# Late modulation of the first block: VectorE adds up the weight rows as scaled additions, TensorE only adds over partitions

### Which function is being tuned?

```python
c_act = jax.nn.silu(c)
mod = c_act @ w_mod[i] + b_mod[i]
sh_m, sc_m, gt_m, sh_f, sc_f, gt_f = [t[:, None, :] for t in jnp.split(mod, N_MOD, axis=-1)]
u = modulate(rmsnorm(h, norm_mix_g[i]), sh_m, sc_m)
...                                     # y: gated DeltaNet of u
h = h + gt_m * y
h = h + gt_f * ec_moe(modulate(rmsnorm(h, norm_ffn_g[i]), sh_f, sc_f), ...)
```

### What was edited?

The eight products of a job are gone. VectorE multiplies the first 128 rows of the piece by their column of silu(c) and adds the other seven times 128 rows as scaled additions, each behind the one before. The sums have two buffers. TensorE then adds over the partitions with a column of ones and turns them into columns, for job n-18 in step n and for the last two in the steps behind it. The ring slot of a late load is released by VectorE's last addition.

```diff
--- before.py
+++ after.py
@@ -377,11 +377,10 @@
         n = self.TILES * P
         self.w = dram["w_mod"][0].rearrange("(k p) n -> p k n", p=P)[:, :, 2 * D:]
         self.ring = m.sb("late_mod_ring", [P, 2, KC, n])
-        self.sums = m.sb("late_mod_sums", [P, n])
-        self.ps = ps[:, 0:n]
+        self.sums = m.sb("late_mod_sums", [P, 2, n])
         self.columns = ps[:, n:n + 2 * 4 * KC].rearrange("p (c v) -> p c v", v=2)
         self.slot = [m.sem(f"late_mod_loaded{i}") for i in range(2)]
-        self.summed, self.moved, self.turned = (m.sem(f"late_mod_{x}") for x in ("summed", "moved", "turned"))
+        self.added, self.summed, self.turned = (m.sem(f"late_mod_{x}") for x in ("added", "summed", "turned"))
 
     def load(self, sp, i):
         if i >= 2:
@@ -389,33 +388,31 @@
         n = self.TILES * P
         sp.dma_start(self.ring[:, i % 2], self.w[:, :, i * n:(i + 1) * n]).then_inc(self.slot[i % 2], 16)
 
-    def sum_on_tensor(self, pe, i):
-        pe.wait_ge(self.slot[i % 2], 16 * (i // 2 + 1))
-        for j in range(KC // GROUPS):
-            for g in range(GROUPS):
-                k = j * GROUPS + g
-                last = self.nc.tensor.matmul(self.ps[g * GW:(g + 1) * GW], self.per["silu_c"][:, k, :], self.ring[:, i % 2, k, :],
-                                             start=(j == 0), stop=(j == KC // GROUPS - 1))
-        last.then_inc(self.summed, 1)
+    def sum_on_vector(self, dve, i):
+        dve.wait_ge(self.slot[i % 2], 16 * (i // 2 + 1))
+        if i >= 2:
+            dve.wait_ge(self.turned, i - 1)
+        total, c = self.sums[:, i % 2], self.per["silu_c"]
+        ins = self.nc.vector.tensor_scalar(total, self.ring[:, i % 2, 0], c[:, 0, 0:1], None, ALU.mult)
+        for k in range(1, KC):
+            ins.then_inc(self.added, 1)
+            dve.wait_ge(self.added, i * (KC - 1) + k)
+            ins = self.nc.vector.scalar_tensor_tensor(out=total, in0=self.ring[:, i % 2, k], scalar=c[:, k, 0:1], in1=total,
+                                                      op0=ALU.mult, op1=ALU.add)
+        ins.then_inc(self.summed, 1)
 
     def turn_on_tensor(self, pe, i):
-        pe.wait_ge(self.moved, i + 1)
+        pe.wait_ge(self.summed, i + 1)
         for b in range(self.TILES):
-            last = self.nc.tensor.matmul(self.columns[:, i * self.TILES + b], self.sums[:, b * P:(b + 1) * P],
-                                         self.per["group_sum"][:, :], start=True, stop=True)
+            last = self.nc.tensor.matmul(self.columns[:, i * self.TILES + b], self.sums[:, i % 2, b * P:(b + 1) * P],
+                                         self.per["ones"][:, 0:2], start=True, stop=True)
         last.then_inc(self.turned, 1)
-
-    def move_on_vector(self, dve, i):
-        dve.wait_ge(self.summed, i + 1)
-        self.nc.vector.tensor_copy(self.sums[:, :], self.ps).then_inc(self.moved, 1)
 
     def finish_on_vector(self, dve):
         per = self.per
         at = per["vector_at"]["b_mod"] + 2 * KC
         dve.wait_ge(self.turned, self.JOBS)
-        for v in range(2):
-            self.nc.vector.tensor_tensor(per["modT"][:, v, 2 * KC:6 * KC], self.columns[:, :, v],
-                                         per["cols"][:, at:at + 4 * KC], ALU.add).then_inc(self.moved, 1)
+        self.nc.vector.tensor_tensor(per["modT"][:, 0, 2 * KC:6 * KC], self.columns[:, :, 0], per["cols"][:, at:at + 4 * KC], ALU.add)
 
 
 class ProjectionPieces:
@@ -644,10 +641,10 @@
                     job = n - LATE_FIRST
                     if job == 0:
                         pe.wait_ge(ctx_moved, 2 * HEADS)
-                    if 1 <= job <= late.JOBS:
+                    if 2 <= job <= late.JOBS:
+                        late.turn_on_tensor(pe, job - 2)
+                    if job == late.JOBS:
                         late.turn_on_tensor(pe, job - 1)
-                    if 0 <= job < late.JOBS:
-                        late.sum_on_tensor(pe, job)
 
             @block.scalar
             def _(act):
@@ -795,7 +792,7 @@
                         dve.wait_ge(g_exp, 1)
                         nc.vector.tensor_scalar(tok[:, :, Q_NEXP, :], tok[:, :, Q_EXP, :], -1.0, None, ALU.mult)
                     if 0 <= n - LATE_FIRST < late.JOBS:
-                        late.move_on_vector(dve, n - LATE_FIRST)
+                        late.sum_on_vector(dve, n - LATE_FIRST)
                     if n in LENGTHS_AT:
                         batch = LENGTHS_AT[n]
                         dve.wait_ge(rooted, batch + 1)
```

### What did one profiled run look like?

How to read it: one execution, slowest core, us unless ns; L and a number is a source line. 1 busy time by engine, 2 the same in 40 slices (tenths; PEclk the granted TensorE clock), 3 DMA queues, 4 the chain that set the end, 5 groups by cost and what they waited for, 6 DMA issues and landing times. The chain is left out here.

```text
span 2424.3 us, 31378 instructions
## 1 busy us (share of the span) xinstructions
PE 2232.2 (92%) x12076; PEld 1487.7 (61%) x12076; DVE 1031.2 (43%) x1839; ACT 624.6 (26%) x1304; POOL 236.5 (10%) x285
## 2 busy tenths in 40 slices
PE   3999999889897999999999999997999989999999
PEld 2788678689874434343434343433777778787777
DVE  3579635646653121111111111103764665665555
ACT  4343225343431111010101010100343341323421
POOL 4323246600010000000000000000000000000000
PEclk8999999899997999999999999999999999999999
DMA  6114666654447999999999999997421104332131
GB/s 239 53 52 141 216 208 235 170 152 120 147 149 320 426 427 426 427 428 427 428 428 427 428 428 427 428 427 296 144 85 52 53 35 174 111 104 70 36 139 52
DMA packets 197871, 577.88 MB, mean 238 GB/s; under 512 B 65944, under 2 KB 100737, under 8 KB 147713
## 3 DMA queue, kind: packets, MB, share of 16 engines
q1 hardware_dynamic: 189592, 563.13, 60.0%
q0 software_dynamic: 2496, 8.40, 1.1%
q10 hardware_dynamic: 5673, 4.83, 0.6%
HBM read 543.81 MB, written 32.51 MB: 238 GB/s over the span
## 5 line engine op out<-in xcount | busy, mean ns | idle before, releaser
L1833 PE MATMUL ps_gate_up<-expert_ring,pair_columns 128*64 128x512 f32 x1024 | 457.4, 600 | 42.9 <-DMA expert_ring<-in_moe_w_up_dram 35.6
L1834 PE MATMUL ps_gate_up<-expert_ring,pair_columns 128*64 128x512 f32 x1024 | 458.4, 601 | 0.0
L1833 PEld LDWEIGHTS ps_gate_up<-expert_ring,pair_columns 128*64 128x64 f32 x1024 | 136.3, 138 | 324.1 <-issue 321.6
L120 PE MATMUL second_bank<-stream_high,columns_high 128*128 128x512 f32 x640 | 262.7, 410 | 10.4 <-PEq L92 6.3
L122 PE MATMUL second_bank<-stream_high,columns_low 128*128 128x512 f32 x640 | 253.6, 396 | 0.0
L121 PE MATMUL second_bank<-stream_low,columns_high 128*128 128x512 f32 x640 | 253.3, 396 | 0.0
L2139 DVE TENSOR_TENSOR hidden_tokens<-silu_gate,ps_gate_up 64x512 f32<-64x512 f32 x64 | 42.3, 691 | 493.0 <-ACT silu_gate L2020 492.5
L1820 PE MATMUL ps_down<-expert_ring,hidden_columns 128*64 128x512 f32 x512 | 226.6, 595 | 0.0
L1821 PE MATMUL ps_down<-expert_ring,hidden_columns 128*64 128x512 f32 x512 | 226.6, 595 | 0.0
L120 PEld LDWEIGHTS second_bank<-stream_high,columns_high 128*128 128x128 f32 x640 | 123.1, 192 | 41.9 <-issue 15.3
L1820 PEld LDWEIGHTS ps_down<-expert_ring,hidden_columns 128*64 128x64 f32 x512 | 67.5, 137 | 130.1 <-issue 126.0
(11 more groups left out here) (532 smaller groups left out, 3789.1 us busy)
## 6 DMA issues: line engine op xcount, KB each, us to landing
expert_ring<-in_moe_w_gate_dram SPq DMA_DIRECT2D x128, 1024.0 KB, 25.8
expert_ring<-in_moe_w_up_dram SPq DMA_DIRECT2D x128, 1024.0 KB, 26.3
expert_ring<-in_moe_w_down_dram SPq DMA_DIRECT2D x128, 1024.0 KB, 25.8
win_ring<-in_gdn_w_in_dram SPq DMA_DIRECT2D x16, 1024.0 KB, 8.0
late_mod_ring<-in_w_mod_dram SPq DMA_DIRECT2D x16, 1024.0 KB, 5.5
stream_raw<-in_w_in_even_dram SPq DMA_DIRECT2D x16, 1024.0 KB, 5.5
stream_raw<-in_w_in_odd_dram SPq DMA_DIRECT2D x16, 1024.0 KB, 5.2
stream_raw<-in_w_ple_gate_dram SPq DMA_DIRECT2D x8, 1024.0 KB, 10.3
```

Of the source, the lines that this page charges most:

```text
L120: nc.tensor.matmul(out, sh, mh, start=start, stop=False)
L1833: mm(psA[LO, c], xe[:, e, k], ex.gate_up[s0][:, j, cols], start=(k == 0), stop=(k == KC - 1))
L1834: last = mm(psA[HI, c], xe[:, e, k], ex.gate_up[s1][:, j, cols], start=(k == 0), stop=(k == KC - 1))
```

### What were the times without the change?

| | us |
|---|---|
| time, median of 3 (range) | 2422.94 (2420.47 to 2424.94) |
| the profiled execution's own time | 2426.08 |
| its span | 2424.3 |
| busy TensorE, VectorE, ScalarE, GpSimd | 2232.2 (92%), 1031.2 (43%), 624.6 (26%), 236.5 (10%) |
| first late sum, last late column product, first work of the next stage | 227.9, 356.8, 360.4 |
| VectorE busy in 240 to 270, 270 to 300, 300 to 330, 330 to 360 | 22.43, 19.73, 10.42, 6.78 |

### Faster or slower?

Run time went up by 1.2%.

The changed kernel takes 2451.15 us, the median of four runs (2447.74 to 2453.36), against 2423.35 us for the kernel before, also of four (2420.47 to 2424.94). The ratio is 1.0115, with a 95% interval of 1.0097 to 1.0132: 27.8 us slower. The forecast was slower, 2432 us within 2420 to 2442. The direction held and the size did not.

A forecast was written before the change was run, and what follows sets the result against it. The prediction took TensorE to bound the kernel where the change acts; 9 to 10 us up to the z steps, nothing net there and 2 us at the end were stated as +10 us, 2433; it predicted 2432 us, 8 in 10 within 2420 to 2442.

The forecast's parts named there:

- TensorE loses 1.0 us in each of 16 steps, 16 us at best: On TensorE, the products of each job, 1.07 us, go away: about 1.0 us in each of 16 steps, 16 at best.
- A job costs VectorE 4.0 us: On VectorE, eight operations of 256 columns replace one copy per job: 0.45 to 0.5 us each, with contention 4.0 us.
- In a q step VectorE needs 9 to 10.5 us, more than the step of 8.3 to 9: On VectorE in q steps, convolution, copies, scalings and the job take 9 to 10.5 us, longer than the step.
- The 1.06 us for a convolution addition: On VectorE in a q step, each of four convolution additions was taken at 1.06 us on average.
- There are 4.6 us of slack for the next weight piece, and the lateness is carried forward: TensorE waits at steps 20, 22, 24 and 26, and the z steps start 9 to 10 us late: Weight piece issued behind job 1's sum, some 11 us later, against 4.6 us slack; z steps start 9 to 10 us later.
- In the z steps VectorE has room, and the later load only eats the gain: In the z steps VectorE has room, but the load goes 3 us later, which eats the gain.
- The last sum adds 2 us at the end: At the end, the last sum, 4 us on VectorE, stands behind the last product and adds 2 us.
- TensorE's speed was taken as given: On TensorE, the removed products were counted at 1.07 us per job; no term for a change of clock.
- The way in which the forecast could have ended on the other side, 2409 us: If loads have more slack, TensorE keeps up to 14 of 16 us: 2409 us; faster by over 0.2%: chance 0.10.

### Why was the prediction right in direction and too small?

The main cause of the 27.8 us is the seven scaled additions per job on VectorE. With them left out and nothing else changed the kernel took 2431.7 us against 2425.5 for the kernel before, so they carry 21.6 of the 27.8 us. They make VectorE's step longer than TensorE's: from the sum of step 16 to that of step 23 VectorE took 11.0 us a step where the steps of the kernel before took 8.7, and its last convolution ended at 311.2 us instead of 295.6. The second cause is a ring through the weight loads: the last addition of a job lets SyncE issue the next weight piece, and the piece, by way of ScalarE's rounding and TensorE, is what a later convolution and sum wait for. With SyncE's late loads moved one pair of steps back in its order, and all additions kept, the kernel took 2442.0 us, so the ring costs 11 us. With both away it took 2411.3 us, 14.3 us faster than before. The two do not add up: with the ring cut the additions cost 30.8 us (16.5 plus 14.3), since then they hold back a kernel that would be faster than before. By the intervals of the ratios each of these differences holds to some 5 or 6 us.

The forecast went through these steps.

- **TensorE loses 1.0 us in each of 16 steps, 16 us at best.** Right. With the additions left out and the ring cut, 14.3 us of it came out as time.

- **A job costs VectorE 4.0 us.** Right when it runs alone: 0.35 us and 3.61 us, a start to start of 3.9 us. One addition of 256 columns is 0.485 us long by the median, and the next starts 0.52 us after it. Over all 16 jobs the mean was 4.4 us, and beside GpSimd the seven additions took up to 8.76 us:

```profile
361.63 8.76 DVE L400 SCALAR_TENSOR_TENSOR late_mod_sums<-late_mod_ring,silu_c,late_mod_sums 128x256 f32<-128x256 f32 x7
```

```profile
362.73 2.62 POOL L526 TENSOR_TENSOR w_in_low<-win_ring,w_in_high 128x1024 fp32r<-128x1024 f32 x1 [11.57 <-ACT w_in_high L656]
...
366.60 2.45 POOL L526 TENSOR_TENSOR w_in_low<-win_ring,w_in_high 128x1024 fp32r<-128x1024 f32 x1
```

The extra 5.15 us match the 5.07 us of the two GpSimd subtractions. The page "SBUF — State Buffer" of the Trainium skill, section "SBUF: two separate sides", says that a VectorE operation with two SBUF inputs and a GpSimd operation that reads SBUF exclude each other for the whole instruction. The trace agrees, by these 5.15 and 5.07 us.

- **In a q step VectorE needs 9 to 10.5 us, more than the step of 8.3 to 9.** The comparison was right, and even low (11.0 against 8.7 us), but nothing in the sum came from it. (The 1.06 us for a convolution addition mixes two shapes; those of 512 columns took 0.88 us on average in the q steps of the kernel before.) This is the first step that failed: the forecast charged only the lateness of the weight pieces to TensorE. With the ring cut, VectorE was busy 140 of 150 us and the kernel was still 16.5 us slower: VectorE's work alone costs more than the whole forecast of +10 us.

- **There are 4.6 us of slack for the next weight piece, and the lateness is carried forward: TensorE waits at steps 20, 22, 24 and 26, and the z steps start 9 to 10 us late.** The slack and the places were right. Job 1 was summed at 249.1 us, as forecast; the piece came 10.6 us late, and TensorE began step 20 6.4 us late, which leaves 4.2 us of slack. What was too small is the lateness carried forward. Since each piece is released by a VectorE that falls further behind, the following pieces came 14.8, 19.8, 23.7, 25.1 and 28.4 us late, and the first z step began 14.0 us late.

- **In the z steps VectorE has room, and the later load only eats the gain.** This is the step that failed by most: no loss was forecast, and the z steps lost another 12 us. VectorE entered them late, with a convolution that ended at 311.2 us while TensorE had begun the first z step at 305.4. Its jobs there took up to 9 us beside GpSimd. The sum of step 25 waited 7.7 us for a product on TensorE behind ScalarE's squares, which stand behind the rounding of the next weight piece. With the loads reordered, the first z step began 6.2 us late and the next stage 14.8: the z steps lost 8.6 us even without the ring. The wait for that product comes from the two buffers of the sums; turning the sums earlier, or in more buffers, was not tried.

- **The last sum adds 2 us at the end.** Wrong in size: it stands behind the last product, but from ScalarE's last move to the next stage it was 5.7 us before and 6.0 us after. Other waits at the end of the stage took about as long before.

- **TensorE's speed was taken as given.** The forecast had no term for it. Behind its pauses of 3.7 us and more in front of a step the products ran at the lower clock, and the mean granted clock of the stage fell from 0.99 to 0.87: TensorE was busy 131 us in both kernels, with 16 us less work in the second. How much of this slowness lies on the path that sets the end, in the change as made, was not isolated. With the additions left out, 16 us of products that nobody reads, put on TensorE, brought the clock from 0.92 to 1.00 and the time from 2431.7 to 2427.4 us.

The forecast's own terms, 9 to 10 us up to the z steps, nothing in them and 2 us at the end, add up to 11 to 12 us and not to the 10 that it states; this changes little. Measured, they were 14.0 us, 12 us and nothing.

The way in which the forecast could have ended on the other side, 2409 us, assumed that the loads had more slack. Slack alone does not give it: with the loads reordered and the additions kept the kernel took 2442.0 us. It took a VectorE that has nothing to add besides, and then the time was 2411.3 us.

### What carries over to other kernels?

Work moved off the bounding engine pays only if the engine that takes it has that much idle time in every step, here 3.6 us a step on an engine already busy 5.4 to 7.8 us of steps of 8.7. If it has not, that engine sets the pace, and it brings its lateness into the steps in which it would have room. When the release of a transfer stands behind such an engine, the transfer's lateness is not one number to be set against one slack: work it out for each transfer in turn (here 10.6 us for the first and 28.4 for the sixth). And when a release moves behind a slower engine, order the loads so that no urgent one stands behind it; that one line was worth 11 us here and nothing in the kernel before.

### What did the hardware show that was not expected?

Work taken off TensorE can lower the clock of the products that stay. In the kernel before, the eight late products of job 0 left 1.2 us of wait before the next product at 230.2 us, and the product of step 17 ran at 0.40 us each. In the kernel after, the same place is a wait of 2.3 us (TensorE, start us, us, idle before):

```profile
229.93 0.47 PE L595 MATMUL ps_spread<-inverse_rows,pick_high_and_low 128*128 128x512 f32 x1 [2.32 <-DVE k_columns L750]
...
231.06 0.51 PE L120 MATMUL ps_lat<-u_columns_high,w_in_high 128*128 128x512 f32 x1
231.37 0.63 PE L121 MATMUL ps_lat<-u_columns_low,w_in_high 128*128 128x512 f32 x1
```

The granted clock of 230 to 234 us was 0.65, and the move behind this product came at 237.7 instead of 236.4 us: 1.3 us lost at once by a step that had 1 us less work. All four kernels that have the late products or unread ones at this place kept the products at 0.40 us; all four that have none there fell to 0.63 us. The length of the wait alone does not decide it. In the kernel after, a wait just as long was followed by products at full speed, and so was one of 2.44 us at 303.93 us:

```profile
250.06 0.49 PE L595 MATMUL ps_spread<-inverse_rows,pick_high_and_low 128*128 128x512 f32 x1 [2.33 <-DVE k_columns L750]
250.40 0.28 PE L597 MATMUL ps_spread<-inverse_rows,pick_high_and_low 128*128 128x256 f32 x1
...
250.51 0.39 PE L120 MATMUL ps_lat<-u_columns_high,w_in_high 128*128 128x512 f32 x1
```

Behind one of only 1.33 us, before step 28, they fell to 0.63 us after the first few. What decides it was not tested. The page "TensorE: Matmul & The Clock Gate" of the Trainium skill, section "HAM oscillation — how this bites in real kernels", describes a kernel whose every tile starts at the low clock since it waits for a DMA before it. The trace agrees at steps 20, 22, 26 and 30, with products of 0.63 us behind the waits on a weight piece; here the wait came by way of ScalarE or GpSimd. It does not at step 24, where the products behind the wait of 2.44 us took 0.40 us.
